# A two-layer mixer block on one core: recurrence steps re-interleaved, small operations moved to GpSimd, attention scaling moved to VectorE

## The edit

It acts in four places of each of the two layers.

- The script's list `first` has 28 R's where it had 34, and there are 41 pieces of the recurrence in all where there were 43. On TensorE, ScalarE and VectorE two `yield`s of the preparation are dropped. So the pieces from the end of the preparation on are taken two R's sooner in number, and the chunk recurrence, which had four of its pieces in `first`, now begins after it, between the attention jobs. The constants `R_PREP`, `R_LOOP` and `R_ATTN` are used nowhere.
- Three multiplications of 128x768 of the preparation (the gate, `bq`, and the r part of `kr`) go from VectorE to GpSimd.
- The first step of the inversion's second matrix (`Um`, two operations of 128x384 for each of two halves) goes from VectorE to GpSimd, with another order of the signs: a mask times the matrix and then the identity minus it.
- The scaling of the attention probabilities of this block's jobs (those with `times`) goes from ScalarE to VectorE.

```diff
@@ -145,7 +145,7 @@
         self.index, self.width, self.items, self.offset = index, 0, [], 0
 
 
-N_R, R_LOOP_END = 43, 39
+N_R, R_PREP, R_LOOP, R_LOOP_END, R_ATTN = 41, 14, 27, 37, 39
 JOBS = {("dil", 1): (0, 1), ("dil", 0): (2, 3), ("dsa", 1): (4, 5), ("dsa", 0): (6, 7)}
 MORE_AT = ("mem v", 1)
 TOP2 = NARENA // 8 * 8 - NMORE * 2 * ITEM
@@ -693,7 +693,7 @@
                 q.wait_ge(*got("gates"))
                 v.tensor_tensor(rl, rl, j.more["gate"], MUL).then_inc(*put("attn_v", ("1/l", j.id)))
                 q.wait_ge(*own("attn_v"))
-            if j.turn == "A" and "times" not in j.more:
+            if j.turn == "A":
                 for p, l in j.scales():
                     v.tensor_scalar(p, p, l, None, MUL).then_inc(*put("attn_v", ("P", j.id)))
         if s == 3:
@@ -720,7 +720,7 @@
                 v.tensor_tensor(lo, po, hi.bitcast(F32), SUB).then_inc(*put("attn_v", free, *[("lo", j.to, c0 + c) for c in range(j.n_out)]))
 
     def attn_a(a, q, j, s):
-        if s == 2 and (j.turn == "V" or "times" in j.more):
+        if s == 2 and j.turn == "V":
             q.wait_ge(*got("1/l", j.id))
             for p, l in j.scales():
                 a.activation(p, p, ACT.Copy, scale=l).then_inc(*put("attn_a", ("P", j.id)))
@@ -884,10 +884,10 @@
 
         first = """cols 0, cols 1, norm, cols 2, zout 0, zout 1, mix 0, mix 1, ple, R, cols 3, zout 2, R, zout 3, mix 2, cols 4, mix 3, R, R,
                    cols 5, zout 4, R, cols 6, mix 4, R, gate 0, zout 5, mix 5, R, gate 1, zout 6, mix 6, R, gate 2, gact 0, R,
-                   rows 2 0, gact 1, R, R, rows 2 1, gact 2, R, rows 2 2, R, R, rows 2 3, R, rows 3 0, rout 2, R, rows 3 1, ropei, R, R,
-                   rows 3 2, R, rows 3 3, FTi, R, rows 0 0, rout 3, R, rows 0 1, R, sel 1 0, R, rows 0 2, R, sel 1 1, sel 0 0,
-                   rows 0 3, R, sel 1 2, sel 0 1, rows 1 0, rout 0, R, sel 1 3, sel 0 2, R, rows 1 1, R, sel 1 4, sel 0 3,
-                   rows 1 2, R, R, sel 1 5, rows 1 3, sel 0 4, R, rout 1, sel 1 6, ropeq, R, sel 0 5, FT, R, sel 0 6, R"""
+                   rows 2 0, gact 1, R, rows 2 1, gact 2, R, rows 2 2, R, rows 2 3, R, rows 3 0, rout 2, R, rows 3 1, ropei, R, rows 3 2, R,
+                   rows 3 3, FTi, R, rows 0 0, rout 3, R, rows 0 1, sel 1 0, R, rows 0 2, sel 1 1, sel 0 0, R, rows 0 3, sel 1 2, sel 0 1, R,
+                   rows 1 0, rout 0, sel 1 3, sel 0 2, R, rows 1 1, sel 1 4, sel 0 3, R, rows 1 2, sel 1 5, R, rows 1 3, sel 0 4, R,
+                   rout 1, sel 1 6, ropeq, R, sel 0 5, FT, R, sel 0 6, R"""
         out, n_r = [], 0
         for x in first.replace("\n", " ").split(","):
             name, *at = x.split()
@@ -952,8 +952,6 @@
             ps = begin_bank("kk2", l, j)
             qpe.wait_ge(*got("kk2", l))
             pe.matmul(ps[:, 0:256], BONES, m.tmp[:, j, :], start=True, stop=True).then_inc(*put("rwkv_pe", ("kk2 sum", l, j)))
-        yield
-        yield
         yield
         yield
         yield
@@ -1211,8 +1207,6 @@
         q.wait_ge(*own("rwkv_v"))
         v.tensor_tensor(m.sg, m.cs, m.sg, SUB).then_inc(*put("rwkv_v", ("cx", l)))
         yield
-        q.wait_ge(*got("sg g", l))
-        v.tensor_tensor(g_, g_, m.tmp, MUL).then_inc(*put("rwkv_v", ("g", l)))
         yield
         for j in range(3):
             q.wait_ge(*got("z", l, 3 + j))
@@ -1233,9 +1226,6 @@
         v.tensor_tensor(m.bq, m.kk, m.aa, MUL).then_inc(*put("rwkv_v", ("b", l)))
         q.wait_ge(*got("e3", l))
         v.tensor_tensor(m.kr[:, :, 0, :], m.kk, m.sg, MUL).then_inc(*put("rwkv_v", ("kkq", l)))
-        q.wait_ge(*got("b", l))
-        q.wait_ge(*got("e2", l))
-        v.tensor_tensor(m.bq, m.bq, m.E2, MUL).then_inc(*put("rwkv_v", ("bq", l)))
         yield
         q.wait_ge(*got("b", l))
         for j in range(3):
@@ -1247,11 +1237,8 @@
             q.wait_ge(*got("z", l, j))
             v.scalar_tensor_tensor(m.tmp[:, j, :], r_[:, j, :], vcol("rwkv_r_k", l, j), m.kq[:, j, :], MUL, MUL) \
                 .then_inc(*put("rwkv_v", ("rk", l)))
-        yield
         q.wait_ge(*own("rwkv_v"))
         v.tensor_tensor(m.kq, m.kq, m.E2, MUL).then_inc(*put("rwkv_v", ("kq", l)))
-        q.wait_ge(*got("e1", l))
-        v.tensor_tensor(m.kr[:, :, 1, :], r_, m.cs, MUL).then_inc(*put("rwkv_v", ("rq", l)))
         yield
         for _ in range(4):
             yield
@@ -1279,13 +1266,6 @@
                     v.tensor_tensor(m.Tm[:, us, :], bc(I64, 1, 6), m.Wm[:, us, :], SUB).then_inc(*put("rwkv_v", ("T", l, 0, b)))
             yield
         yield
-        for b in range(2):
-            us = slice(6 * b, 6 * b + 6)
-            q.wait_ge(*got("M", l, "b", b, 1))
-            q.wait_ge(*got("prep pe", l))
-            v.scalar_tensor_tensor(m.Um[:, us, :], m.Mb[:, us, 0:64], -1.0, bc(C("level0t"), 1, 6), MUL, MUL).then_inc(*put("rwkv_v"))
-            q.wait_ge(*own("rwkv_v"))
-            v.tensor_tensor(m.Um[:, us, :], m.Um[:, us, :], bc(I64, 1, 6), ADD).then_inc(*put("rwkv_v", ("U", l, 0, b)))
         yield
         for lv in range(1, 6):
             for b in range(2):
@@ -1377,8 +1357,32 @@
 
     def rwkv_g(g_, q, l):
         m = lm[l]
-        gate = m.zm[:, 9:12, :]
-        for _ in range(30):
+        r_, gate = m.zm[:, 0:3, :], m.zm[:, 9:12, :]
+        yield
+        q.wait_ge(*got("sg g", l))
+        g_.tensor_tensor(gate, gate, m.tmp, MUL).then_inc(*put("rwkv_g", ("g", l)))
+        yield
+        for _ in range(4):
+            yield
+        q.wait_ge(*got("b", l))
+        q.wait_ge(*got("e2", l))
+        g_.tensor_tensor(m.bq, m.bq, m.E2, MUL).then_inc(*put("rwkv_g", ("bq", l)))
+        yield
+        q.wait_ge(*got("e1", l))
+        q.wait_ge(*got("z", l, 2))
+        g_.tensor_tensor(m.kr[:, :, 1, :], r_, m.cs, MUL).then_inc(*put("rwkv_g", ("rq", l)))
+        yield
+        for _ in range(7):
+            yield
+        for b in range(2):
+            us = slice(6 * b, 6 * b + 6)
+            q.wait_ge(*got("M", l, "b", b, 1))
+            q.wait_ge(*got("prep pe", l))
+            g_.tensor_tensor(m.Um[:, us, :], m.Mb[:, us, 0:64], bc(C("level0t"), 1, 6), MUL).then_inc(*put("rwkv_g"))
+            q.wait_ge(*own("rwkv_g"))
+            g_.tensor_tensor(m.Um[:, us, :], bc(I64, 1, 6), m.Um[:, us, :], SUB).then_inc(*put("rwkv_g", ("U", l, 0, b)))
+        yield
+        for _ in range(12):
             yield
         for c in range(4):
             b, hf = c // 2, c % 2
```

## The computation

```python
def first_block(x, p, ...):
    for i in range(DEPTH):                      # DEPTH = 2
        h = rms_norm(x, norm_g[i])
        z = h @ w_in[i]
        z_a, z_b, z_c = split_cols(z, (RWKV_IN_WIDTH, DSA_IN_WIDTH, DIL_IN_WIDTH))
        y_a = rwkv7_branch(z_a, ...)            # recurrence, 6 heads of 64
        y_b = dsa_branch(z_b, cos, sin, icos, isin)   # top-64 attention, 4 heads
        y_c = dilated_branch(z_c, cos, sin)     # banded attention, 3 groups of 2 heads
        y = jnp.concatenate([y_a, y_b, y_c], axis=-1)
        x = x + y @ w_out[i]
        ...

def rwkv7_branch(z, ...):
    ...
    def step(state, inp):
        r_t, w_t, k_t, v_t, kk_t, a_t = inp
        sa = jnp.einsum('bhvk,bhk->bhv', state, -kk_t)
        state = (state * w_t[:, :, None, :]
                 + sa[..., None] * (kk_t * a_t)[:, :, None, :]
                 + v_t[..., None] * k_t[:, :, None, :])
        return state, jnp.einsum('bhvk,bhk->bhv', state, r_t)
    _, y = lax.scan(step, s0, ...)
    ...                                         # group norm, bonus
    return (y * jax.nn.silu(g.astype(f32))).astype(z.dtype)
```

## The kernel as it stood

| | |
|---|---|
| median of 3 runs | 1371.82 us (1368.34 to 1374.11) |
| the profiled execution's own time | 1374.11 us |
| its span | 1372.2 us |
| TensorE matmul busy | 1162.1 us (85%) |
| VectorE busy | 944.5 us (69%) |
| ScalarE busy | 686.8 us (50%) |
| GpSimd busy | 118.2 us (9%) |
| chain that ended last, by engine | TensorE 42%, VectorE 35%, ScalarE 15%, issue 5% |

### Profiler output for the unedited kernel

The page is one execution under the profiler, slowest core; times in us unless marked ns, Lnnn a source line. Parts: engine busy times, 40 slices in busy tenths (PEclk is TensorE's granted clock), DMA queues, the critical chain, the costliest instruction groups (busy, mean ns, idle before and its releaser), DMA issues.

```text
span 1372.2 us, 24887 instructions
## 1 busy us (share of the span) xinstructions
PE 1162.1 (85%) x10397; PEld 1073.4 (78%) x10397; DVE 944.5 (69%) x1719; ACT 686.8 (50%) x1248; POOL 118.2 (9%) x126
## 2 busy tenths in 40 slices
PE   6899866888999569679867899997978869999796
PEld 6878755878888459578845799996977849999696
DVE  5687865666977746677768568886548475788752
ACT  5552235556522255555447556655444464656541
POOL 2000000110000002240000011110011001011100
PEclk9899957989999769889959899998998869999898
DMA  8332200354331005424410244544534304445450
GB/s 331 108 136 94 94 1 14 121 174 140 128 128 63 1 1 193 146 92 173 173 62 1 75 161 166 185 159 174 197 116 154 123 1 144 148 171 184 143 181 31
DMA packets 24448, 167.55 MB, mean 122 GB/s; under 512 B 2704, under 2 KB 2832, under 8 KB 8336
## 3 DMA queue, kind: packets, MB, share of 16 engines
q1 hardware_dynamic: 24336, 165.96, 34.6%
HBM read 164.90 MB, written 1.05 MB: 121 GB/s over the span
## 4 chain that ended last, share of the span: by engine, by line
PE 42%; DVE 35%; ACT 15%; issue 5%; DMA 1%; POOL 1%; POOLq 0%; DVEq 0%; SPq 0%; ACTq 0%
DVE WL L381 8%; PE ps L427 8%; PE ps L424 7%; PE ps L422 7%; DVE ARENA L2027 5%; ACT WH L368 4%; DVE FR L381 4%; PE ps L445 2%; PE ps L453 2%; ACT ARENA L745 2%; PE ps L447 2%; ACT FR L368 2%; DVE ARENA L2019 2%; PE ps L643 2%; DMA raw<-wst_in 1%
## 5 line engine op out<-in xcount | busy, mean ns | idle before, releaser
L381 DVE TENSOR_TENSOR WL<-raw,WH 128x1024 fp32r<-128x1024 f32 (+4 forms) x225 | 263.0, 1189 | 133.0 <-ACT WH L368 132.5
L422 PE MATMUL ps<-FR,WH 128*128 128x256 f32 x1248 | 308.3, 287 | 30.9 <-ACT WH L368 15.1
L424 PE MATMUL ps<-FR,WH 128*128 128x256 f32 x1248 | 305.2, 285 | 2.9 <-POOL FR L501 1.4
L422 PEld LDWEIGHTS ps<-FR,WH 128*128 128x128 f32 x1248 | 243.0, 195 | 36.4 <-ACT WH L368 12.0
L368 ACT ACTIVATE WH<-raw 128x1024 fp32r<-128x1024 f32 (+4 forms) x225 | 217.5, 989 | 104.0 <-PE ps L427 61.9
L424 PEld LDWEIGHTS ps<-FR,WH 128*128 128x128 f32 x1248 | 242.4, 194 | 6.8 <-POOL FR L501 2.9
L422 PE MATMUL ps<-FR,FR 128*128 128x256 f32 x680 | 171.2, 288 | 8.5 <-ACT FR L497 7.4
L427 PE MATMUL ps<-FR,WL 128*128 128x256 f32 x1248 | 171.4, 280 | 1.3 <-DVE WL L381 1.3
L424 PE MATMUL ps<-FR,FR 128*128 128x256 f32 x680 | 170.2, 287 | 0.9 <-DVE FR L501 0.7
L381 DVE TENSOR_TENSOR FR<-raw,FR 128x1024 fp32r<-128x1024 f32 (+2 forms) x100 | 117.4, 1193 | 74.6 <-ACT FR L368 74.5
L427 PEld LDWEIGHTS ps<-FR,WL 128*128 128x128 f32 x1248 | 157.1, 191 | 2.0 <-DVE WL L381 2.0
(11 more groups left out here) (308 smaller groups left out, 1794.1 us busy)
## 6 DMA issues: line engine op xcount, KB each, us to landing
raw<-wst_in SPq DMA_DIRECT2D x123, 1024.0 KB, 5.0
raw<-wst_in SPq DMA_DIRECT2D x17, 896.0 KB, 4.6
raw<-wst_in SPq DMA_DIRECT2D x11, 768.0 KB, 4.4
raw<-wst_in SPq DMA_DIRECT2D x4, 912.0 KB, 4.7
cst<-cst_in SPq DMA_DIRECT2D x1, 1681.0 KB, 15.5
X<-xT_in SPq DMA_DIRECT2D x2, 512.0 KB, 6.4
ARENA<-memT_in SPq DMA_DIRECT2D x1, 1024.0 KB, 6.0
out_dram<-X SPq DMA_DIRECT2D x2, 512.0 KB, 2.6
```

The source lines that it names most:

```text
L381: v.tensor_tensor(lo[:, 0:cols], src, hi[:, 0:cols].bitcast(F32), SUB).then_inc(*put("split_lo", ("lo", i)))
L422: pe.matmul(out, hv[:, k, :], src.hi[:, c, :], start=k0 == 0 and k == ks[0], stop=False)
L424: pe.matmul(out, hv[:, k, :], src.lo[:, c, :], start=False, stop=False)
```

## Forecast, written ahead of the run

The limit was taken to change by stretch: VectorE in the preparation, TensorE in the inversion, engine hops between recurrence and attention. Gains of 2 x (2 + 0.5 + 0.5) = 6 us took 1371.8 to 1366 us, range 1350 to 1379.

## Timing with the edit

The edit cost 0.79% of the run time.

The changed kernel takes 1382.91 us (median of 7 runs, 1379.48 to 1385.20), the kernel before 1371.82 us beside it (7 runs). The ratio is 1.0079 with a 95% interval of 1.0056 to 1.0100, so the change costs 11 us. The profiled execution of the changed kernel took 1390.62 us, 7.7 us more than its median, and its span is 1388.8 us; so its rows are read for single instructions and waits, and sums over the whole span are not compared.

What follows compares the result with a forecast made beforehand.

Steps and rivals of the forecast that it cites:

- VectorE is relieved of 5.05 us a layer, of which 2 are gained: Preparation, each layer: three multiplications and four operations leave VectorE, 5.05 us; 2 us counted as gained, where VectorE is the limit.
- GpSimd's results have slack before TensorE needs them.: Preparation and inversion start: moved work takes GpSimd 2 us per large multiplication, 4 us for the start, mostly with slack.
- Four pieces between attention jobs, net 0.5 us a layer gained: New order: some 5 us of TensorE work leaves the full stretch; four latency-bound pieces lengthen the attention part; net 0.5 us gained.
- the way to lose that was named: Attention jobs: half of the four pieces' 16 us exposed, 3 us returned earlier; 1377 us; chance of slower by over 0.5%: 0.19.
- the late recurrence: Rival for the order alone: four recurrence pieces between attention jobs are not hidden, 8 to 12 us slower; no chance given.
- The scaling gains 0.5 us a layer.: Attention probabilities: scaling on VectorE at 0.35 us replaces four on ScalarE, 1.60 us together, and saves a hop; about 0.5 us.

## Review

### Why the prediction was wrong

It gave 1366 us, 6 us faster, with a range of 1350 to 1379; the kernel takes 1382.91 us, 11 us slower.

**The main cause.** In each of the two layers TensorE stands still in the preparation of the recurrence, waiting for VectorE's low parts of the projection weights (`WL`, L381). Its wait there is 5.1 us at one place where it was 0.3 us (0.6 in the second layer). Two parts of the change make it. First, one dropped `yield` puts the multiplications behind the Newton step ahead of two weight splits in VectorE's program: that `yield` moved alone, in the kernel before, made TensorE wait 4.3 us there and cost 8.6 us in all (ratio 1.0062, 1.0044 to 1.0080), of which the traces place 5.6 in the input projection of the two layers. Second, the GpSimd multiplications run beside those splits and stretch the two from 2.35 to 5.58 us: the GpSimd part alone cost 8.7 us (1.0070, 1.0048 to 1.0091). In the whole change they lengthen the same wait, so they do not add. Taking either out of the changed kernel leaves 7.0 to 7.8 us of the 11; both taken out at once was not run, nor was the share of each in the whole settled closer than the intervals allow.

In the trace of the changed kernel the loss looks at first as if it stood elsewhere. Between the 15th and the 35th weight split of a layer, which is most of the input projection, the kernel is 0.5 us faster than before (1.5 in the second layer), and from there to the first split behind the attention jobs 9.5 us slower (6.0 in the second layer). But the new list moves some 200 matmuls from the first stretch to the second, so the first should have become much shorter. With the one `yield` put back it is 5.6 and 5.4 us shorter. In the changed kernel TensorE is idle for 10 us more in this stretch, both layers together (8.2 against 3.0 us, and 8.1 against 3.3), and its clock is 0.95 in place of 1.00. These are readings of one execution each, and only their size is to be compared with the 11 us.

**"VectorE is relieved of 5.05 us a layer, of which 2 are gained": this is the step that failed.** The 5.05 us were taken off, and the estimate of 2 us for a large multiplication on GpSimd was fair: 1.84 us where VectorE did not hold it up. But it was priced as if the two engines worked side by side. Beside VectorE's work the GpSimd multiplications took 2.45 and 2.80 us and VectorE's two splits 3.2 us longer. Two such multiplications merely added to the kernel before, on constants and read by nobody, cost 5.3 us (1.0037, 1.0017 to 1.0057). The gain counted as 4 us for both layers was a loss.

**"GpSimd's results have slack before TensorE needs them."** So it was, and it was the wrong question: in the two layers of the changed kernel the trace shows no wait of TensorE or VectorE for GpSimd. With the GpSimd part alone, TensorE waited in the first layer 2.2 us longer for `WL`, which GpSimd does not make, and 1.7 us for the masked matrices that VectorE makes. An engine off the critical path set the speed of the one on it.

**The dropped yields were given no price.** The prediction read the order as a question of where inversion and recurrence go. What VectorE would now do later was not asked: three multiplications, 2.9 us (four and 3.8 us where they all stay on VectorE), moved ahead of 2.35 us of splits that TensorE already waited for, as its 0.3 us at that place before show. With all pieces put back in their old places but the dropped yields kept, the kernel still lost 6.5 us (1.0050, 1.0031 to 1.0069).

**"Four pieces between attention jobs, net 0.5 us a layer gained", and the way to lose that was named (half of the four pieces exposed, 8 us, against 3 us returned).** The exchange itself was seen about right. The estimate was that some 5 us leave the input projection and nearly as much comes back among the attention jobs. With the changed kernel's `yield` put back, the stretch of the input projection is 5.6 and 5.4 us shorter in the two layers than before and the one with the attention jobs 5.8 and 6.4 us longer: a net loss of 0.2 and 1.0 us, in one execution and with the GpSimd work in it, so neither a gain nor a loss is shown. With the new order alone (7.7 us slower, 1.0063) the attention jobs' stretch is 4.4 and 4.9 us longer, not 8, and the projection's only 2.9 and 3.0 us shorter. That last is close to the 3 us of the named way to lose, but by TensorE's wait for the splits and not by the late recurrence: with the recurrence back in its old places, and the dropped yields kept, 6.5 of the 7.7 us stayed.

**"The scaling gains 0.5 us a layer."** Alone it made 1.0010 (0.9997 to 1.0022); neither a gain nor a loss is shown. The duration behind it was right, 0.35 us for 128x256.

### What to carry to other kernels

When pieces of an in-order program are merged or moved, look at what on that engine now comes later, and who waits for it: the instruction delayed matters more than the one advanced. Before work goes to an idle engine, ask whether the busy one slows down beside it; adding that work as a dummy to the kernel as it is gives the price in one run. And when a part costs what a rival predicts, look for the place of the loss before believing the rival: here the total nearly fitted the late recurrence, and so did the stretch with the attention jobs, which had grown. Only the stretch that should have shrunk by more, and the run with the recurrence back in its old places, told otherwise.

### What the runs showed of the hardware

GpSimd and VectorE hold each other up for about one instruction. A split of 128x1024 on VectorE, 1.22 us by itself, took 2.85 us beside a GpSimd multiplication of 128x768, and a product of 128x512 with both inputs in SBUF took 1.98 us, where the same took 0.68 us. Between these two VectorE ran a product with one input from PSUM while GpSimd was at work, and it took 0.41 us, as in the kernel before. It goes by who is first: a multiplication of VectorE that had started 0.17 us ahead of GpSimd's kept its 0.95 us, and GpSimd's took 2.45 instead of 1.84. The other way round, GpSimd's gate multiplication began at 41.58 us and kept its 1.83 us, and two VectorE operations of 128x256 with both inputs in SBUF (L1507), begun 0.29 us later, took 2.23 us together where they took 0.88 before. So this multiplication costs VectorE 1.35 us too. The Trainium skill states this rule in "SBUF — State Buffer", section "Who interferes with whom": a VectorE instruction with two SBUF inputs contends with a GpSimd instruction that reads SBUF, the later of the two blocks, and one with at most one SBUF input, outside the two-port modes, does not contend. The traces here agree with all three, with the numbers above.

A wait of TensorE costs more than itself. Behind the wait of 5.1 us the granted clock was 0.50 (1.2 GHz) from 80 to 88 us. The eight matmuls that ended the wait, in TensorE's timeline after and before (start, duration, the idle time ahead in brackets):

```profile
79.90 1.99 PE L427 MATMUL ps<-FR,WL 128*128 128x256 f32 x8 [5.09 <-DVE WL L381]
```

```profile
76.12 1.21 PE L427 MATMUL ps<-FR,WL 128*128 128x256 f32 x8 [0.34 <-DVE WL L381]
```

They take 0.78 us more behind the long wait than behind the short one.
